# Query up-projection with rotary and plain units in turn and six staging tiles; cross attention's queries loaded four steps ahead

## The edit

The staging ring has six tiles for four. In the up-projection the three blocks of a pair are made side by side: for each 512 positions a rotary unit, then the two plain ones, and the plain ones are all evicted by ScalarE; the three stores of a pair follow after its last unit. In the cross attention the ring of query tiles has five for three, loads are issued four steps ahead instead of two, and the HCT store is issued by ScalarE instead of SyncE. `part` is no longer used for queries, but still for keys.

```diff
--- before.py
+++ after.py
@@ -670,7 +670,7 @@
         def p1_gen():
             DB.items = banks[:]
             cqnT, ckvnT, cosT, sinT = P["cqnT"], P["ckvnT"], P["cos"], P["sin"]
-            ob = Ring(tiles("ob", 4, [128, S], BF16))
+            ob = Ring(tiles("ob", 6, [128, S], BF16))
             t1s = Ring(tiles("ro", 4, [128, 512], F32))
 
             def part(o, c, bk, r_bk, first):
@@ -719,20 +719,22 @@
             w = w_get("uq")
             for pr in range(4):
                 wb = w.sub(4 * pr, 4)
-                for ci in range(2):
-                    o = ob.next()
-                    for tb in range(4):
-                        cols = slice(tb * 512, (tb + 1) * 512)
-                        yield from fm_unit(wb, ci * 128, 128, lambda kc: cqnT[:, kc, cols], [cqnT.rs[tb]],
-                                           lambda bk, r_bk: part(o, cols, bk, r_bk, tb == 0), q=4)
-                    hh = 2 * pr + ci
-                    fw.dma("sp", QNT_d[hh * 128:(hh + 1) * 128, :], o[:], reads=[o.r], accs=[dr("QNT", hh)])
-                o = ob.next()
+                o3 = [ob.next() for _ in range(3)]
                 for tb in range(4):
                     cols = slice(tb * 512, (tb + 1) * 512)
-                    yield from fm_unit(wb, 256, 128, lambda kc: cqnT[:, kc, cols], [cqnT.rs[tb]],
-                                       lambda bk, r_bk: rotate(o, tb, bk, r_bk), q=4)
-                fw.dma("sp", QRT_d[pr * 128:(pr + 1) * 128, :], o[:], reads=[o.r], accs=[dr("QRT", pr)])
+                    for ci in (2, 0, 1):
+                        o = o3[ci]
+
+                        def ev(bk, r_bk):
+                            if ci == 2:
+                                rotate(o, tb, bk, r_bk)
+                            else:
+                                copy("act", o[:, cols], bk[:, 0:512], [r_bk], [o.r] if tb == 0 else [], [o.r] if tb else [])
+                        yield from fm_unit(wb, ci * 128, 128, lambda kc: cqnT[:, kc, cols], [cqnT.rs[tb]], ev, q=4)
+                for ci in range(2):
+                    hh = 2 * pr + ci
+                    fw.dma("sp", QNT_d[hh * 128:(hh + 1) * 128, :], o3[ci][:], reads=[o3[ci].r], accs=[dr("QNT", hh)])
+                fw.dma("sp", QRT_d[pr * 128:(pr + 1) * 128, :], o3[2][:], reads=[o3[2].r], accs=[dr("QRT", pr)])
                 if pr == 0:
                     marks.add("UQ0")
             w_done("uq")
@@ -1255,7 +1257,7 @@
         def c_gen():
             kmT, vm = P["kmT"], P["vm"]
             hb2 = P["hb2"] = mem.alloc("hb2", [128, 8, 8, 128], BF16)
-            cqs = tiles("cq", 3, [128, 2, 512], BF16, top=True)
+            cqs = tiles("cq", 5, [128, 2, 512], BF16, top=True)
             czs = Ring(tiles("cz", 6, [128, 1024], BF16, top=True))
             rds = Ring(tiles("rdc", 4, [128, 1], F32, top=True))
             hcs = tiles("hc", 4, [128, 1024], BF16, top=True)
@@ -1265,8 +1267,8 @@
 
             def loads(si):
                 h, qb = steps[si]
-                fw.dma("sp", cqs[si % 3][:], CQT_d[h * 256:(h + 1) * 256, qb * 512:(qb + 1) * 512].rearrange("(k p) t -> p k t", p=128),
-                       reads=[dr("CQT", 2 * h, qb), dr("CQT", 2 * h + 1, qb)], writes=[cqs[si % 3].r])
+                fw.dma("sp", cqs[si % 5][:], CQT_d[h * 256:(h + 1) * 256, qb * 512:(qb + 1) * 512].rearrange("(k p) t -> p k t", p=128),
+                       reads=[dr("CQT", 2 * h, qb), dr("CQT", 2 * h + 1, qb)], writes=[cqs[si % 5].r])
 
             def loads_z(t):
                 if t < 16:
@@ -1275,7 +1277,7 @@
 
             def scores(si):
                 h, qb = steps[si]
-                cq = cqs[si % 3]
+                cq = cqs[si % 5]
                 ps = []
                 for mt in range(2):
                     bk, r_bk = bank.next()
@@ -1297,10 +1299,10 @@
                     return
                 o = hos.next()
                 copy("act", o[:], btb, [r_bt], [o.r])
-                fw.dma("sp", HCT_d[t // 8, :, t % 8, :], o[:].rearrange("p a b -> p (a b)"), reads=[o.r], accs=[dr("HCT", t // 8)])
-
-            loads(0)
-            loads(1)
+                fw.dma("act", HCT_d[t // 8, :, t % 8, :], o[:].rearrange("p a b -> p (a b)"), reads=[o.r], accs=[dr("HCT", t // 8)])
+
+            for si in range(4):
+                loads(si)
             for b in range(4):
                 loads_z(b)
             yield 4.0
@@ -1313,8 +1315,8 @@
             turns = []
             for si, (h, qb) in enumerate(steps):
                 ps = nxt
-                if si + 2 < 16:
-                    loads(si + 2)
+                if si + 4 < 16:
+                    loads(si + 4)
                 if si + 1 < 16:
                     nxt = scores(si + 1)
                     yield 1.0
```

## The computation

```python
def rms_norm(x, g):
    xf = x.astype(jnp.float32)
    y = xf * lax.rsqrt(jnp.mean(xf * xf, axis=-1, keepdims=True) + EPS)
    return (y * g.astype(jnp.float32)).astype(x.dtype)
...
    for l in range(DEPTH):
        h = rms_norm(x, norm[l])
        proj = h @ w_in[l]                                      # (B,S,IN_DIM)
        (m_qk, m_v, m_o, m_z, m_i, m_f,
         a_cq, a_ckv, a_kr, a_z,
         c_q, c_z, gates) = split_cols(proj)
...
        # --- branch B: multi-head latent attention with decoupled rotary key
        q_all = (rms_norm(a_cq, cq_norm[l]) @ w_uq[l]).reshape(B, S, A_HEADS, A_DQK)
        q_nope, q_rope = q_all[..., :A_NOPE], q_all[..., A_NOPE:]
        q_rope = apply_rope(q_rope, cos[:, :, None, :], sin[:, :, None, :])
        kv = (rms_norm(a_ckv, ckv_norm[l]) @ w_ukv[l]).reshape(B, S, A_HEADS, A_NOPE + A_DV)
        k_nope, v_a = kv[..., :A_NOPE], kv[..., A_NOPE:]
        k_rope = apply_rope(a_kr, cos, sin)                     # (B,S,A_ROPE), shared by heads
        qa = jnp.concatenate([q_nope, q_rope], axis=-1)
        ka = jnp.concatenate([k_nope, jnp.broadcast_to(k_rope[:, :, None, :], (B, S, A_HEADS, A_ROPE))], axis=-1)
        ha = causal_block_attention(qa, ka, v_a) * jax.nn.silu(a_z)

        # --- branch C: cross-attention into memory tokens
        mkv = (rms_norm(mem, mem_norm[l]) @ w_mem_kv[l]).reshape(B, N_MEM, 2, C_HEADS, C_DH)
        hc = memory_attention(c_q.reshape(B, S, C_HEADS, C_DH), mkv[:, :, 0], mkv[:, :, 1])
        hc = hc * jax.nn.silu(c_z)

        # --- per-channel sigmoid-gated merge, single output projection, residual add
        g_m = jax.nn.sigmoid(gates[..., 0:D_MODEL])
        g_a = jax.nn.sigmoid(gates[..., D_MODEL:2 * D_MODEL])
        g_c = jax.nn.sigmoid(gates[..., 2 * D_MODEL:3 * D_MODEL])
        merged = g_m * (hm @ w_br_m[l]) + g_a * (ha @ w_br_a[l]) + g_c * (hc @ w_br_c[l])
        x = x + merged @ w_out[l]

    return rms_norm(x, final_norm)
```

## The kernel as it stood

| what | value |
|---|---|
| time, median of 3 runs | 2834.3 us (2826.67 to 2911.93) |
| the profiled execution's own time | 2831.67 us |
| its span on the slowest core | 2830.6 us (cores: 2807.6 to 2830.6) |
| PE busy | 2695.9 us, 95% |
| DVE busy | 1107.1 us, 39% |
| ACT busy | 915.2 us, 32% |
| POOL busy | 533.7 us, 19% |
| chain that ended last | PE 87%, DMA 5%, ACT 3%, DVE 3%, issue 2% |
| HBM | 369.12 MB read, 72.68 MB written |

### One profiled run, no edit

The page is one execution under the profiler, slowest core; times in us unless marked ns, Lnnn a source line. Parts: engine busy times, 40 slices in busy tenths (PEclk is TensorE's granted clock), DMA queues, the critical chain, the costliest instruction groups (busy, mean ns, idle before and its releaser), DMA issues.

```text
span 2830.6 us, 41358 instructions; the slowest of 8 cores (2807.6 to 2830.6 us)
## 1 busy us (share of the span) xinstructions
PE 2695.9 (95%) x13767; PEld 1332.1 (47%) x14037; DVE 1107.1 (39%) x2027; ACT 915.2 (32%) x1792; POOL 533.7 (19%) x636
## 2 busy tenths in 40 slices
PE   6989899999999999989889899999999999999998
PEld 3534344574547544444444444444444444444443
DVE  4635566448485467355553321111111111110433
ACT  5532255437463456345443311111111111110211
POOL 0002200100201212243330022222222222221000
PEclk9999999999999999999999999999999999999999
DMA  8536634333325322545244654454574654446561
GB/s 238 133 93 153 181 85 105 79 89 101 92 63 131 84 56 60 112 128 166 94 103 129 177 89 73 77 79 75 79 165 73 108 79 75 78 77 122 196 206 80
DMA packets 140817, 310.26 MB, mean 110 GB/s; under 512 B 14337, under 2 KB 72513, under 8 KB 133441
## 3 DMA queue, kind: packets, MB, share of 16 engines
q0 software_dynamic: 42048, 134.27, 29.1%
q1 hardware_dynamic: 95682, 162.85, 17.5%
q10 hardware_dynamic: 2880, 10.49, 1.1%
HBM read 369.12 MB, written 72.68 MB: 156 GB/s over the span
## 4 chain that ended last, share of the span: by engine, by line
PE 87%; DMA 5%; ACT 3%; DVE 3%; issue 2%; SPq 0%; DVEq 0%; ACTq 0%; POOL 0%; POOLq 0%
PE bk L289 85%; DMA xo<-x 1%; DMA mv<-MV 1%; DMA w<-wA 1%; DMA cq<-CQT 1%; DVE ro L302 1%; PE bk L488 1%; ACT junk L293 0%; ACT e L293 0%; DVE e L309 0%; ACT L293 0%; DMA HCT<-ho 0%; DMA QNT<-ob 0%; ACT hm L297 0%; SPq L134 0%
## 5 line engine op out<-in xcount | busy, mean ns | idle before, releaser
L289 PE MATMUL bk<-hT,wg 128*128 128x512 bf16 x2985 | 678.2, 380 | 4.6
L289 PE MATMUL bk<-w,hT 128*128 128x512 bf16 (+1 forms) x3016 | 596.8, 346 | 23.5 <-DMA w<-wA 5.9
L289 PE MATMUL bk<-hT,w 128*128 128x512 bf16 x2062 | 488.0, 381 | 5.8 <-ACT e L297 2.0
L289 PEld LDWEIGHTS bk<-hT,wg 128*128 128x128 bf16 x3072 | 301.2, 98 | 362.8 <-issue 4.5
L289 PEld LDWEIGHTS bk<-w,hT 128*128 128x128 bf16 x3072 | 298.4, 98 | 269.5 <-issue 33.7
L293 ACT ACTIVATE sh<-bk 128x512 f32<-128x512 f32 x184 | 109.9, 597 | 849.4 <-PE bk L289 843.1
L289 PE MATMUL bk<-hb,wb 128*128 128x512 bf16 x1530 | 345.6, 379 | 0.3
L289 PEld LDWEIGHTS bk<-hT,w 128*128 128x128 bf16 x2112 | 206.0, 98 | 233.7 <-issue 8.4
L309 DVE SCALAR_TENSOR_TENSOR tm<-sh,bk 128x512 f32<-128x512 f32 x124 | 85.3, 688 | 559.2 <-PE bk L289 559.2
L289 PEld LDWEIGHTS bk<-hb,wb 128*128 128x128 bf16 x1536 | 150.3, 98 | 181.0
L302 DVE TENSOR_TENSOR den<-den,Pa 128x512 f32<-128x512 f32 (+3 forms) x288 | 180.2, 626 | 120.6 <-ACT Pa L293 109.8
(11 more groups left out here) (181 smaller groups left out, 2483.4 us busy)
## 6 DMA issues: line engine op xcount, KB each, us to landing
wg<-wGB POOLq DMA_DIRECT2D x96, 512.0 KB, 5.3
w<-wA POOLq DMA_DIRECT2D x48, 516.0 KB, 11.1
wb<-wGB POOLq DMA_DIRECT2D x96, 256.0 KB, 4.3
xt<-x SPq DMA_DIRECT2D x16, 1024.0 KB, 9.0
xo<-x SPq DMA_DIRECT2D x16, 1024.0 KB, 6.5
out<-xo SPq DMA_DIRECT2D x16, 1024.0 KB, 5.8
wo<-wOUT POOLq DMA_DIRECT2D x4, 2048.0 KB, 18.1
w<-wA POOLq DMA_DIRECT2D x16, 500.0 KB, 15.4
```

The costliest lines, as they stand in the source:

```text
L289: fw.op("pe", lambda e: e.matmul(bk[o] if not isinstance(o, bass.AP) else o, lhsT=lhsT, rhs=rhs, start=start, stop=stop), reads=reads, wri ...
```

## On the chip

The edit saved 0.76% of the run time.

The kernel with the change takes 2809.95 us in the median of 5 runs (2807.49 at the lowest), against 2833.57 us before. The ratio is 0.9924, with a 95% interval of 0.9906 to 0.9942: some 21.5 us or 0.8% less. In some executions of every kernel the cores of one die, or of both, show a lower granted clock and take longer (2911.93 us is one); the ratios and comparisons here leave them out.

What follows compares the result with a forecast made beforehand. The prediction took TensorE to bound the kernel; 9 us from the up-projection and 6 us from cross attention sum to 15 us, so 2834 - 15 = 2819 us, with a range of 2806 to 2833.

Steps and rivals of the forecast that it cites:

- Step 1: Whole kernel: TensorE, busy in 95% of the span, sets the time; only its losses in the two touched stages can return.
- Step 2: Up-projection, 270 to 320 us: 13 us idle because four kr loads hold SyncE's queue until 285.54, ahead of query stores.
- Step 3: Up-projection: six tiles delay the first store wait about 7 us, leaving 3 us of stall; 9 us back with Step 4.
- Step 4: Up-projection: alternating rotary and plain units load VectorE 2.1 us per 2.6 us of matmuls, so its bursts stop holding banks.
- Step 5: Cross attention: most of 7.0 us of cq load waits and half of 3.8 us behind ho copies return, about 6 us.
- Step 6: Whole kernel: 9 us from the up-projection plus 6 us from cross attention make 15 us, giving 2819 us.
- The way to the other side: Both stages: larger store and load bursts, HCT stores behind hb loads and an added layout wait would end at 2838 us.

## Afterwards

### Why the prediction was right in size, and where its reasons failed

**The main cause.** The whole change takes 10.4 us off the up-projection and 7.4 us off the cross attention in the mean of the eight cores, of 21.5 us in the total. In the up-projection, two more staging tiles let TensorE run on while stores are slow to land: six tiles alone took that stage from 56.5 to 47.8 us, of the 46.1 us that the whole change reaches. In the cross attention, query loads issued four steps ahead took it from 107.3 to 101.2 us alone, of the 99.9 us of the whole change. By the total, the whole up-projection part alone gave 0.32% (9 us) and the loads four ahead alone 0.34% (9.6 us).

**Step 1: TensorE bounds the kernel, and only its idle time in the two stages can be won.** Right in the main. The time between the stages moved by 1.6 us in the mean (1202.1 to 1200.5), where the cores of one kernel differ by 10, and the time behind them by 0.1 (1194.7 to 1194.8). Not all that was won is idle time. In the mean of the cores TensorE's idle time fell from 11.5 to 4.2 us in the up-projection and from 9.7 to 3.9 in the cross attention, 7.3 and 5.8 us; its busy time fell too, from 45.0 to 42.0 and from 97.6 to 96.0. In the up-projection the matmuls are the same, so those 3.0 us are matmuls that no longer run at the lower clock.

**Step 2: the stall in the up-projection comes from SyncE's queue, held by four kr loads (the key's rotary part, asked for by the latent attention).** Wrong. That the staging tiles ran out is right: on the core shown before, TensorE waits 8.0 us for ScalarE's eviction copies to free the banks, and ScalarE waits 14.7 us for a query store to free a staging tile.

```profile
PE bk L289 <- ACT ob L297: 8.0, 2, 6.8
...
  ACT ob L297: 14.7, 1
```

The queue was held from 268.35 to 285.54 us, but that was a symptom. With the wait between the kr loads taken away the first query stores were issued at 270.13 instead of 285.69 us, and then took 17.0 us to land instead of about 3.4; the stage fell only from 56.5 to 55.0 us. The cause is the load of the next 2 MB block of weights, asked for at 264 us just before. The DMA queues of the kernel before from 264 to 284 us, q0 with the loads that GpSimd issues and q1 with SyncE's (packets, MB, share of the 16 engines' time), and two of the issues (size, median us to landing):

```profile
q0 software_dynamic: 571, 2.09, 69.6%
q1 hardware_dynamic: 282, 0.91, 13.6%
...
w<-wA POOLq DMA_DIRECT2D x3, 516.0 KB, 14.4
KRT<-ob SPq DMA_DIRECT2D x1, 512.0 KB, 4.0
```

The weights take 69.6% of the DMA engines' time in those 20 us, and SyncE's loads and stores share the engines with them. With that block asked for some 25 us later, and nothing else changed, a kr load took 2.4 us instead of 6.2, the queue was held for 6 us instead of 17, and the stage took 49.6 us instead of 56.5. (The total stayed the same, 1.0001: the time came back behind the stage, in part as a wait of 1.3 to 4.3 us for the late block.) The DMA share of 0.97 stood in the very row from 270 to 280 us that the prediction rested on, and was not used. Whether the block weighs so much by its size alone, or also because it is converted from F32 to BF16 on its way, no run separates.

The Trainium skill, "DMA: Bandwidth & Descriptors", section "Issuing engines are not separate DMA queues", says that DMAs started by ScalarE, SyncE or GpSimd run interleaved on the same 16 engines, so another issuing engine saves only issue time. The traces agree: GpSimd's weight load stretched SyncE's stores to 17.0 us, and HCT stores moved from SyncE's to ScalarE's queue landed no sooner (medians by core of 4.0 to 5.0 us, before 2.4 to 5.6), with no measurable change of the total.

**Step 3: six tiles put the first wait for a store 8 units (7 us) later, so that 3 us of the long stall remain, and 9 us come back in all.** Right, and nearly in size: 10.4 us. Of the long stall nothing remained: with the change TensorE is busy for all of 280 to 300 us. This step needs only that the store lands late, which is why the number survived a wrong cause. TensorE's wait behind the eviction copies was 8.0 us on the core shown before and 3.7 us on the one after. Part of the gain is clock. Before, the granted clock was 0.81 and 0.85 from 280 to 300 us, around the hole, which means some of that time at 1.2 instead of 2.4 GHz; after, it was 1.00. On six of the eight cores the longest matmul of the stage took 379 ns after the change, where it had been 631 to 635 ns on all eight.

**Step 4: rotary and plain units in turn keep VectorE from holding the banks.** Little of it. Six tiles in the old order gave 47.8 us, with the new order and engine 47.2 us in one kernel and 46.1 in the other: 0.6 to 1.7 us, where the cores of one kernel differ by 5 or 6. Over all executions on record the mean of the cores' spans is 2.8 us lower with the order and engine than with six tiles alone, so some 3 us are possible. TensorE's wait for the rotary products fell from 5.0 to 2.3 us on the cores shown, but six tiles alone had already brought it to 2.2 to 3.3 us.

**Step 5: cross attention gives 6 us: most of 7.0 us for cq loads, half of 3.8 us for HCT stores.** Right for the cq loads, and in the mean of the cores the stage gave 7.4 us. With the loads four steps ahead alone TensorE's wait for cq fell from 5.8 to 0.2 us in the mean of the cores, and the stage by 6.1. Moving the HCT store alone hardly touched the wait that the prediction priced: it is 2.3 us behind the `ho` copies before and 2.1 after that. With the whole change it is 1.1. Late cq loads hit the cores unequally. Before, the stage took 104.6 to 113.6 us by core; with only the up-projection changed it took up to 116.9 us, on a core where TensorE waited 13.8 us for cq. With the loads four ahead alone the longest was 102.9 us. That the slowest core gains more than the mean from this is not resolved: over all executions its span fell by 7.8 us and the mean of the cores by 6.9. The prediction also took only the waits and not the low clock beside them. The cross attention's stretches of the kernel before, on its slowest core:

```profile
1570.00:1590.00 20.00, 16.46 (x91) 8.37 (x93) 4.13 (x15) 7.22 (x10) 1.06 (x2) 0.83 1.02 247
1610.00:1636.00 26.00, 20.65 (x115) 10.31 (x116) 10.03 (x33) 9.22 (x13) 0.95 (x2) 0.87 0.61 154
```

The columns are length, busy PE, PEld, DVE, ACT and POOL, granted clock, DMA share and GB/s. The clock of 0.83 and 0.87 stands beside idle times of 3.5 and 5.4 us; the same stages of the kernel after, on its own slowest core and some 10 us earlier:

```profile
1560.00:1580.00 20.00, 16.67 (x100) 8.94 (x99) 4.83 (x17) 6.90 (x11) 1.06 (x2) 0.91 1.00 241
1600.00:1626.00 26.00, 24.59 (x145) 12.55 (x143) 11.55 (x29) 5.73 (x7) 7.66 (x9) 1.00 0.61 144
```

In the first, busy time is nearly the same (16.67 for 16.46 us) but holds 100 matmuls for 91, and 99 weight loads for 93, at a granted clock of 0.91 for 0.83. The matmul count of before lacks some records; the weight loads say 6% more work in the same busy time. DMA is as full as before (share 1.00), and the remaining wait there is behind a cz load. The HCT store's part is at most about 1.2 us of the stage in the mean, less than the cores differ, and in the total it is not resolved: 1.0013, with an interval of 0.9984 to 1.0041.

**Step 6: the sum of 15 us.** Measured were 21.5 us, and 2809.95 us lies inside the range of 2806 to 2833. The sum was 9 for the up-projection and 6 for the cross attention. They gave 10.4 and 7.4 us in the mean of the cores, and the time between them 1.6 that the sum did not have: 19.4 us. The other 2 us are within what two series of one kernel differ by; a part fits the spread of the cores, which the sum did not have either: over the executions the slowest core lay 9.1 us above the mean of the eight before and 7.6 after. That the up-projection's term came out although its cause was wrong is luck in part: more staging tiles help against a late store whatever makes it late.

**The way to the other side**, that larger bursts of stores and the shared queue would hold TensorE as before, did not happen. A hole does remain at the end of the up-projection: from 300 to 310 us TensorE is busy for 6.26 of 10 us, with a DMA share of 0.94, and waits 3.7 us behind the eviction copies. The new order of the stores is not needed for it. With six tiles alone, on one core, in the same place:

```profile
PE bk L289 <- ACT ob L297: 3.7, 1, 3.7
```

By core this wait is 0.3 to 3.7 us there and 0.6 to 4.3 us with the whole change.

**Still open:** why the cq loads come later when the weights are asked for later, and the rest of the 6.8 us between the two stages that this cost; and whether the order of the units is worth some 3 us with six tiles, or nothing.

### What to carry to other kernels

When a queue of DMA instructions is held by waits, look at how long its transfers take to land and at the DMA share of the same stretch before blaming the order: issuing earlier into full DMA engines moves the wait and does not shorten it. Depth (one more pair of staging tiles, loads two steps earlier) covered the slow landings here, in one stage while their cause was still misread. Size a gain on all cores and not on one: here the late loads cost a core between 2 and 14 us. And add the time that matmuls run at the lower clock around each long wait: in the up-projection it was 3.0 of the 10.4 us.

### What the runs showed of the hardware that was not expected

The weight load of the software queue moved 2.09 MB for 69.6% of the DMA engines' time over 20 us, the hardware queue 0.91 MB for 13.6%: per byte that arrives, the weights cost twice as much engine time (33% for each MB against 15%). The program keeps them as F32 in DRAM and receives them as BF16; counted by the 4.18 MB read it is 17% for each MB, an estimate from the same figures. Beside this load a store of 512 KB that lands in about 3.4 us otherwise took 17.0 us, and a load of 128 KB that otherwise lands in 2.4 us took 6.2 us, and 10.9 us when all four were issued at once with the stores behind them.
